# The output-gate group of a first projection, moved in sixteen parts into the attention that follows it

## What was changed

The gate group leaves the projection's loop, and its sixteen parts (three matmuls each) are placed between the steps of the attention, into banks 6 and 7. `key_query`, which writes the same banks, moves behind the first transposes of the inversion. The silu of the gate moves behind ScalarE's softmax, and the product with the gain `on` from VectorE's softmax to its third level. The transposes of q and k wait for `cum_done` as well.

```diff
@@ -489,7 +489,18 @@
                                        half == 0 and kc == 0 and c % 2 == 0, half == 1 and kc == 3)
                     m.then_inc(S["chunk_used"], 1)
 
-            def attention(heads, qTt, kTt, v, done, fill, before=None):
+            def gate_part(i):
+
+                half, kc, t = i // 8, i // 2 % 4, i % 2
+                n = N_IN + 12 + half
+                if i % 8 == 0:
+                    pe.wait_ge(S["lo_done"], n + 1)
+                m = passes(bank[6 + t][:, :], split_x(4 * half + kc, t * P, P), split_w(n, kc * BLK, BLK),
+                           i // 2 == 0, i // 2 == 7)
+                if i % 8 == 7:
+                    m.then_inc(S["chunk_used"], 1)
+
+            def attention(heads, qTt, kTt, v, done, fill, before=None, between=None):
 
 
 
@@ -527,8 +538,12 @@
                 for i in range(heads + 1):
                     if i + 2 < heads:
                         scores(i + 2)
+                    if between:
+                        between(i, 0)
                     if i < heads:
                         turn(i)
+                    if between:
+                        between(i, 1)
                     if i >= 1:
                         weigh(i - 1)
                     if i in fill:
@@ -561,8 +576,8 @@
             turn_rows(h, 4, 1)
 
             pe.wait_ge(S["col_done"], 1)
-            for g in range(7):
-                free = (None, None, ("zT_out", 1), ("zT_out", 2), ("zT_out", 3), ("z_out", 1), ("z_out", 2))[g]
+            for g in range(6):
+                free = (None, None, ("zT_out", 1), ("zT_out", 2), ("zT_out", 3), ("z_out", 1))[g]
                 if g < 3:
                     col_group(N_IN + 2 * g, g % 2, free, 0 if g == 0 else None)
                 else:
@@ -607,6 +622,7 @@
                     m.then_inc(S["cum_ps"], 1)
 
             pe.wait_ge(S["norm_add"], 1)
+            pe.wait_ge(S["cum_done"], 1)
             for w, src in enumerate((zq, zk)):
                 if w == 1:
                     pe.wait_ge(S["bias_done"], 1)
@@ -617,7 +633,7 @@
                                          src[:, t, hh * P:(hh + 1) * P], ident)
                     m.then_inc(S["qk_tr"], 1)
 
-            pe.wait_ge(S["z_out"], 4)
+            pe.wait_ge(S["z_out"], 3)
             pe.wait_ge(S["bc_done"], 2)
             for i in range(8):
                 m = pe.matmul(bank[i // 4][:, (i % 4) * P:(i % 4 + 1) * P], bc8[:, i, :], cst(C_U),
@@ -650,9 +666,15 @@
                     m = pe.matmul(bank[2 + t][:, hh * P:(hh + 1) * P], bc8[:, t * H0 + hh, :], ident,
                                   start=True, stop=True)
                 m.then_inc(S["gcb_ps"], 1)
-            attention(H0, qT, kT, zv, 0, {0: lambda: pe.wait_ge(S["v_done"], 1), 1: key_query,
+            GATE_AT = {(0, 0): (0, 6), (0, 1): (6, 7), (1, 0): (7, 9), (1, 1): (9, 10), (2, 0): (10, 12),
+                       (2, 1): (12, 13), (3, 0): (13, 14), (3, 1): (14, 15), (4, 0): (15, 16)}
+
+            def gate_parts(i, at):
+                for part in range(*GATE_AT.get((i, at), (0, 0))):
+                    gate_part(part)
+            attention(H0, qT, kT, zv, 0, {0: lambda: pe.wait_ge(S["v_done"], 1),
                                           3: lambda: strengths(0), 4: lambda: strengths(1)},
-                      lambda: pe.wait_ge(S["kv_done"], 1))
+                      lambda: pe.wait_ge(S["kv_done"], 1), gate_parts)
 
             pe.wait_ge(S["o_done"], H0)
             for i in range(8):
@@ -676,6 +698,8 @@
                     for i in range(8):
                         m = pe.transpose(bank[i // 4][:, (i % 4) * P:(i % 4 + 1) * P], n[:, i, :], ident)
                     m.then_inc(S["z_ps"], 2)
+                    pe.wait_ge(S["z_out"], 4)
+                    key_query()
                     continue
                 for t in range(NT):
                     pe.wait_ge(S["xy_done"], 2 * (lv - 1) + t + 1)
@@ -1060,12 +1084,12 @@
                     act_e.activation(t24[:, :, :], pre[:, :, :], ACT.Ln).then_inc(S["softplus_l"], 1)
                     act_e.wait_ge(S["small_in"], 16 * len(SMALL))
                     act_e.activation(coef[:, 4:8], smallv("al", 4), ACT.Exp).then_inc(S["softplus_l"], 1)
-                if c >= 7 and c % 2 == 1:
+                if c in (7, 9, 11):
                     g = c // 2
                     act_e.wait_ge(S["chunk_used"], 2 * g + 2)
                     for b in range(2):
-                        m = act_e.activation((zq, zk, zv, gg)[g - 3][:, b, :], bank[2 * (g % 2) + b][:, :],
-                                             ACT.Copy if g < 6 else ACT.Silu, scale=rstd[:, b:b + 1])
+                        m = act_e.activation((zq, zk, zv)[g - 3][:, b, :], bank[2 * (g % 2) + b][:, :],
+                                             ACT.Copy, scale=rstd[:, b:b + 1])
                     m.then_inc(S["z_out"], 1)
                 if c in (4, 6, 8):
                     g = c // 2 - 2
@@ -1107,6 +1131,10 @@
             act_e.wait_ge(S["diff_done"], 1)
             act_e.activation(DT[:, :, :], DT[:, :, :], ACT.Exp).then_inc(S["decay_done"], 1)
             softmax(H0, 0, rows_out)
+            act_e.wait_ge(S["chunk_used"], N_IN + 14)
+            for b in range(2):
+                m = act_e.activation(gg[:, b, :], bank[6 + b][:, :], ACT.Silu, scale=rstd[:, b:b + 1])
+            m.then_inc(S["z_out"], 1)
             for lv in range(1, len(LEVELS)):
                 for b in range(2):
                     act_e.wait_ge(S["z_ps"], 2 * lv + b + 1)
@@ -1526,7 +1554,7 @@
 
 
             softmax(H0, 0, lambda i: bias0[:, i, :],
-                    {0: weighted_values, 1: causal_decay, 2: lambda: head_gain(gg, H0, "on")})
+                    {0: weighted_values, 1: causal_decay})
 
             dve.wait_ge(S["decay_done"], 2)
 
@@ -1586,6 +1614,9 @@
                     turned(1, 6, 0)
                 if lv in (2, 3):
                     split(N_OUT + lv - 1)
+                if lv == 3:
+                    dve.wait_ge(S["z_out"], 4)
+                    head_gain(gg, H0, "on")
 
             dve.wait_ge(S["u_ps"], 1)
             dve.tensor_copy(vn[:, 0, :], bank[0][:, :]).then_inc(S["vn_done"], 1)
```

## The program it belongs to

```python
def even_mixer(h, w_in, ...):
    z = h @ w_in
    fq, fk, fv, ff, gq, gk, gv, ga, gb, gg = jnp.split(z, offsets, axis=-1)
    q = rms_norm(to_heads(fq, FOX_HEADS), fox_q_norm)
    k = rms_norm(to_heads(fk, FOX_HEADS), fox_k_norm)
    v = to_heads(fv, FOX_HEADS)
    log_f = jax.nn.log_sigmoid(ff.astype(F32) + fox_f_bias.astype(F32)).transpose(0, 2, 1)
    fox_out = from_heads(forgetting_attention(q, k, v, log_f))
    gdn_out = gdn_branch(gq, gk, gv, ga, gb, gg, gdn_conv, gdn_a_log, gdn_dt_bias, gdn_o_norm)
    return jnp.concatenate([fox_out, gdn_out.astype(fox_out.dtype)], axis=-1) @ w_out

# in gdn_branch and the rule that it calls:
    M = jnp.where(strict, jnp.einsum('bhncd,bhnsd->bhncs', kb, k) * decay, 0.0)
    A = jnp.eye(C, dtype=F32) + M          # solved against v and k
    attn = jnp.einsum('bhncd,bhnsd->bhncs', q, k) * decay
    ...
    o = rms_norm(o.transpose(0, 2, 1, 3), o_norm) * jax.nn.silu(gg.astype(F32).reshape(B, S, GDN_HEADS, HEAD_DIM))
```

## The kernel as it stood

| | before |
|---|---|
| median of three runs, us | 1561.39 (1560.57 to 1562.08) |
| span of the profiled execution, us | 1558.8 |
| TensorE matmul busy, us (share) | 1504.3 (97%) |
| VectorE busy, us (share) | 1214.6 (78%) |
| ScalarE busy, us (share) | 994.6 (64%) |
| chain that ended last: TensorE, VectorE, ScalarE | 94%, 4%, 1% |

### Profiler output for the unedited kernel

The page is one execution under the profiler, slowest core; times in us unless marked ns, Lnnn a source line. Parts: engine busy times, 40 slices in busy tenths (PEclk is TensorE's granted clock), DMA queues, the critical chain, the costliest instruction groups (busy, mean ns, idle before and its releaser), DMA issues.

```text
span 1558.8 us, 20889 instructions
## 1 busy us (share of the span) xinstructions
PE 1504.3 (97%) x7775; PEld 1271.4 (82%) x7775; DVE 1214.6 (78%) x1043; ACT 994.6 (64%) x852; POOL 40.2 (3%) x30
## 2 busy tenths in 40 slices
PE   7998999999998699999999999999999999999998
PEld 7887889999786588888888888888888888888886
DVE  4867665555685678988888888888898898888885
ACT  4753254444556377777777777777768777777774
POOL 1020000000040000000000000000000000000000
PEclk9998999999999899999999999999999999999999
DMA  9530146555552289999999999999999999999992
GB/s 342 167 124 1 55 136 205 181 181 189 183 171 92 87 292 357 360 337 357 364 335 359 358 335 357 358 339 361 356 360 330 361 358 345 355 362 336 357 359 100
DMA packets 194031, 427.30 MB, mean 274 GB/s; under 512 B 6802, under 2 KB 29556, under 8 KB 193860
## 3 DMA queue, kind: packets, MB, share of 16 engines
q1 hardware_dynamic: 193556, 425.93, 76.8%
q0 software_dynamic: 432, 0.81, 0.2%
HBM read 425.66 MB, written 1.05 MB: 274 GB/s over the span
## 4 chain that ended last, share of the span: by engine, by line
PE 94%; DVE 4%; ACT 1%; issue 0%; DMA 0%; SPq 0%; POOL 0%; DVEq 0%; ACTq 0%
PE bank L433 28%; PE bank L435 28%; PE bank L434 27%; PE bank L855 2%; PE bank L862 2%; PE bank L672 2%; PE bank L898 2%; PE bank L419 0%; DMA raw<-in_e_w_in_dram 0%; DVE att_s L1349 0%; ACT arena L1179 0%; ACT x_hi L987 0%; DVE arena L1579 0%; PE bank L587 0%; DVE misc L1353 0%
## 5 line engine op out<-in xcount | busy, mean ns | idle before, releaser
L1271 DVE TENSOR_TENSOR w_lo<-raw,w_hi 128x2048 fp32r<-128x2048 f32 x402 | 920.9, 2299 | 229.1 <-ACT w_hi L963 228.6
L963 ACT ACTIVATE w_hi<-raw 128x2048 fp32r<-128x2048 f32 x402 | 769.8, 1917 | 330.4 <-PE bank L435 330.3
L433 PE MATMUL bank<-w_hi,x_hi 128*128 128x512 f32 x1120 | 441.8, 395 | 5.4 <-DVE x_lo L1804 2.7
L435 PE MATMUL bank<-w_lo,x_hi 128*128 128x512 f32 x1120 | 436.3, 390 | 0.0
L434 PE MATMUL bank<-w_hi,x_lo 128*128 128x512 f32 x1120 | 435.8, 389 | 0.0
L433 PEld LDWEIGHTS bank<-w_hi,x_hi 128*128 128x128 f32 x1120 | 210.4, 188 | 48.1 <-issue 4.4
L435 PEld LDWEIGHTS bank<-w_lo,x_hi 128*128 128x128 f32 x1120 | 210.2, 188 | 44.5
L434 PEld LDWEIGHTS bank<-w_hi,x_lo 128*128 128x128 f32 x1120 | 210.5, 188 | 41.7
L433 PE MATMUL bank<-w_hi,a_hi 128*128 128x512 f32 x536 | 222.9, 416 | 0.0
L435 PE MATMUL bank<-w_lo,a_hi 128*128 128x512 f32 x536 | 209.3, 390 | 0.0
L434 PE MATMUL bank<-w_hi,a_lo 128*128 128x512 f32 x536 | 208.6, 389 | 0.0
(11 more groups left out here) (304 smaller groups left out, 986.0 us busy)
## 6 DMA issues: line engine op xcount, KB each, us to landing
raw<-in_o_exp_w_gate_up_dram SPq DMA_DIRECT2D x224, 1024.0 KB, 5.7
raw<-in_o_exp_w_down_dram SPq DMA_DIRECT2D x112, 1024.0 KB, 5.2
raw<-in_e_ffn_w_gate_up_dram SPq DMA_DIRECT2D x22, 1024.0 KB, 5.0
raw<-in_e_w_in_dram SPq DMA_DIRECT2D x14, 1024.0 KB, 12.1
raw<-in_o_w_qkv_dram SPq DMA_DIRECT2D x12, 1024.0 KB, 5.1
raw<-in_e_ffn_w_down_dram SPq DMA_DIRECT2D x11, 1024.0 KB, 4.7
raw<-in_e_w_out_dram SPq DMA_DIRECT2D x4, 1024.0 KB, 5.0
raw<-in_o_w_out_dram SPq DMA_DIRECT2D x4, 1024.0 KB, 4.9
```

The lines of the kernel that those rows point to most:

```text
L433: pe.matmul(dst, lhs[0], rhs[0], start=first, stop=False, skip_group_check=True)
L435: return pe.matmul(dst, lhs[0], rhs[1], start=False, stop=final, skip_group_check=True)
L963: act_e.activation(w_hi[:, k % SPL, :], raw[:, k % RAW, :], ACT.Copy).then_inc(S["hi_done"], 1)
L1271: dve.tensor_tensor(w_lo[:, k % SPL, :], raw[:, k % RAW, :], w_hi[:, k % SPL, :].bitcast(f32), ALU.subtract).then_inc(S["lo_done"], 1)
```

## Expected

TensorE was taken to set the pace before the attention and stay nearly always busy in it. 1561.4 - 2.8 (attention) + 1.0 (key-query) + 1.0 (gain product) = 1560.6, shaded to 1560.0 us; range 1556.8 to 1562.8.

## Measured

Change in run time: -0.14%.

The changed kernel took 1560.93 us in the median of 20 runs (1558.28 to 1565.13), the kernel before 1562.99 us in runs beside it. The ratio is 0.9986 with a 95% interval of 0.9980 to 0.9992: faster, by 1.2 to 3.1 us, about 2.1 us by the medians. One run of the kernel before, 2550.73 us, is an outlier. On another chip the same two kernels gave 1560.42 and 1562.23 us, ratio 0.9993 (0.9984 to 1.0002); that interval alone does not exclude that nothing was gained.

What follows compares the result with a forecast made beforehand.

Steps and rivals of the forecast that it cites:

- shading: Whole kernel: the summed 1560.6 us was lowered to 1560.0 us, since a part of the clock loss may go.
- TensorE was nearly always busy in the old attention: Attention from 117.6 us to the second strengths product: 12.2 us, TensorE nearly always busy, half of it at clock near 0.50.
- The time to the end of ScalarE's first softmax step: Ahead of the attention: first softmax step ready about 9.0 us sooner, at 108.6 instead of 117.6 us.
- The gain there: Attention: ends 1.3 to 4.3 us sooner, say 2.8 us, with the gate parts in and key-query out.
- the good case: Attention: parts fill the gaps and the clock holds full, 3 us less, ending at 125.5 us.
- base case: Attention: 12.2 - 2.9 + 11.0 = 20.3 us from 108.2, ending at 128.5 instead of 129.8 us.
- The wait for the bias: Ahead of the attention: query-key part waits for the bias, ending at 99.8 us, then for VectorE's products until 103.0 us.
- The key-query products: Behind the first transposes: clock at 0.50 and little TensorE idle time, costing some 1 us after a warmer start of L672.
- The gain product: Behind the split of VectorE's level three: a 1.2 us product where VectorE is busy, about 1.0 us onto the path.
- The table load: ScalarE before the softmax: the 1.28 us return from silu to exp goes, part of the first softmax step's earlier readiness.

## Afterwards

### Why the prediction was right in its outcome, and which steps were off

The forecast was a small gain within 0.2%: 1560.0 us, likeliest no more than 3 us below before. It came out so: 1560.93 us against 1562.99 us beside it, ratio 0.9986. That the level came so close is in part luck: the forecast took off 0.8 us by its sum, 1.4 us after shading, from a median of 1561.39 us (three runs); the gain was 2.1 us, from a median of 1562.99 us (twenty runs).

Two stretches of the trace are used below. Both begin where VectorE negates the attention's bias. The attention stretch ends with the second product of `strengths`, the stage where VectorE splits the last activations for the output projection. Both kernels were traced in two executions.

**The main cause.** The gate group, 48 matmuls or 11.0 us of TensorE, used to run ahead of an attention in which TensorE waited for the softmax (busy for 2.5 of the 5.5 us ahead of its first transposes) and fell to half clock (0.50 for 3 us behind them). Now it runs inside it. From the first gate matmul to the end, the attention is 17.9 us of TensorE busy without a gap at clock 1.00; before it was 12.2 us at mean clock 0.72, with nothing of the gate in it. Put back as one block ahead of the attention, with every other part of the change kept, the attention stretch took 32.6 us instead of 27.4 us, and the kernel 1568.22 us against 1561.82 us for the one before. Of the 5.2 us, 2.7 us were idle time of TensorE and 2.5 us were matmuls at a lower clock. So the overlap makes the gain, and without it the change loses.

**Why 11 us moved saved only two.** The forecast said that TensorE was nearly always busy in the old attention, so that the group would lengthen it and only a few us would be left. This held. The time to the end of ScalarE's first softmax step fell from 18.8 us to 11.3 us, or to 9.9 us in the execution without a clock drop ahead of it (forecast: 9.8 us); the rest grew from 12.2 to 17.5 us in both. The gain there was put at 1.3 to 4.3 us, say 2.8; the two traces of the changed kernel give 2.2 and 3.6 us against the first of before, 1.4 and 2.8 us against the second.

**Half clock or full.** The forecast took full clock inside the attention as the good case only, with 17.3 us behind the first softmax step; its base case had 20.3 us. Measured were 17.5 us, and the clock was 1.00 in all five traces with parts between the steps. That base case was also started at 108.2 us, though the first softmax step had been put at 108.6 us, so by its own numbers it gained 0.9 us and not 1.3.

**The wait for the bias.** The forecast had TensorE wait for the bias, but not that its clock could be low behind it. The wait was 3.02 us, and behind it the cumulated-sum products ran at clock 0.53 and took 3.4 us in one execution, and 1.95 us in another execution of the same kernel. The Trainium skill, "TensorE: Matmul & The Clock Gate", What's actually happening, says that the number of slow matmuls at the start of one and the same kernel differs from run to run; these two traces show such a difference in the middle of a kernel. That the wait brings the clock down was not shown: with the wait filled by extra matmuls the products took 1.95 us too, as they do in most traces with the wait open.

**The key-query products.** About 1 us was charged for them behind the first transposes. That step was mis-sized: from the end of the attention to the end of the first level it took 16.4 and 15.4 us, against 15.8 and 16.8 us before. They do delay the level's start, by 2.1 and 1.3 us, but the level then runs at full clock, in 5.7 and 5.6 us; with the products moved ahead into idle time it started earlier and took 7.2 us. The two effects cancel within 0.6 us.

**The gain product.** About 1.0 us was forecast for its place behind VectorE's third level, where a split and a mask already fill the engine. Behind the fifth level instead, the stage took 96.5 us and not 97.3 us: 0.8 us, and the mechanism was as told.

**The sum.** Against the first trace of before, the terms add up to what the stage gained: 2.2 us in the attention, less 0.6 us up to the end of the first level and 0.8 us for the gain product, is 0.8 us in the first execution; 3.6 us, plus 0.3, less 0.8, is 3.1 us in the second. The two executions differ by 1.4 us through the cumulated-sum products and by 0.9 us through the matmuls ahead of the first level, which ran at clock 0.50 in the first and 0.63 in the second.

**The table load.** The forecast gave the return to the exp table, 1.28 us, a part in the earlier start. The kernel before with the silu left out lost that load and its first exp came 1.3 us sooner, but the kernel took 1563.17 against 1562.81 us: VectorE's second softmax step ended 20.0 us into the attention stretch as before. The load was no part of the gain; in the changed kernel too ScalarE waits 2.5 us for that step of VectorE, longer than the load would take. The Trainium skill, "ScalarE: Activation LUTs", What ACT_TABLE_LOAD costs, puts a switch at about 2.66 us with its drain. The trace does not agree: the load took 1.28 us, and no more than that came back when it was gone.

**Spreading in nine places.** It is worth little: with all parts in one lump, behind the scores of the third head and ahead of the first transposed softmax, the attention stretch took 28.3 us against 27.4 us. ScalarE and VectorE use the lump to get steps ahead.

**What stays open.** The code behind the stage is the same in all kernels, and took 1361.9 to 1365.2 us in the traces of these runs. That spread is larger than the gain. Part of it is TensorE's clock: from 280 to 300 us behind the end of the stage it was 1.00 in the three traces with the shortest rest (1361.9 to 1362.2 us) and 0.83 in the one with the longest. It was 1.00 in two traces of 1363.6 us as well, so this is not all, and why an execution gets the lower clock was not settled. The kernel with the block lost 6.4 us where its stage shows 3.1 us; of the remainder 2.5 us lie behind the stage, in the unchanged code, and 0.8 us ahead of it, and their cause is open.

### What to carry to other kernels

Independent matmuls are worth most behind the first steps of a chain that waits on other engines: here they filled its waits and TensorE stayed at full clock, and the slower engines got ahead meanwhile. Count what they add there before counting what they leave: 11.0 us moved, 1.4 to 3.6 us saved in the attention. Look at a wait that the move opens elsewhere: behind one of 3.02 us the products took 1.5 us longer in some executions, though the wait is not shown to be the cause. Moving a product into idle time can gain nothing if the work behind it then starts at a lower clock, as the first level did here.

### What the runs showed of the hardware that was not expected

After the same 3.02 us wait, the same sixteen 128x128 matmuls took 3.4 us in two executions (granted clock 0.53 in both) and 1.95 us in four others. In the kernel before, the first level took 7.2 and 8.2 us in two executions, at mean clock 0.77 and 0.67. At differences of 0.1%, one trace of each kernel can therefore show a gain of 0.8 us or of 3.3 us for one and the same edit.
